# Later loads of input tiles 4 to 7 and later norms in the head of a streaming encoder step

### Which function is being tuned?

```python
def _rmsnorm(x, g):
    xf = x.astype(jnp.float32)
    y = xf * lax.rsqrt(jnp.mean(xf * xf, axis=-1, keepdims=True) + EPS)
    return (y * g.astype(jnp.float32)).astype(x.dtype)

h = _rmsnorm(x, g_pre)
proj = h @ w_in                                   # (b, L, 8 * 1024)
xa, ba, ca, za, xb, zb, ga, gb = jnp.split(proj, cuts, axis=-1)
u = ca * xa
up = jnp.concatenate([conv_hist, u], axis=1)
conv = conv_b + sum(conv_w[k] * up[:, k:k + L] for k in range(CONV_W))
ya = ((ba * conv) * jax.nn.silu(za)) @ w_a_out
# pooled: trailing means of xb over windows of 2, 4, 8, 16; d = pooled - xb
mixed = jnp.einsum('blgc,gcd->blgd', d, w_grp).reshape(b, L, D_POOL) * pool_scale
yb = (mixed * jax.nn.silu(zb)) @ w_b_out
m = jax.nn.sigmoid(ga) * ya + jax.nn.sigmoid(gb) * yb ; o = m @ w_o
x1 = x + _rmsnorm(o, g_post)
out = x1 + (p[i] @ w_ple) * jax.nn.sigmoid(x1 @ w_pgate)
```

### Which lines change?

The row `g_pre` is issued by ScalarE at the start of the program and no longer by SyncE ahead of the tiles. Tile 4's load waits for ring slot 0 (before: for tile 3), tile 5's for slot 1 (before: slot 0), tile 6's and tile 7's for slot 4 (before: slots 2 and 3). The norm of tile 4 moves from ahead of BA into the hook `conv`, that of tile 5 from hook `xa` to hook `v`; the loads of tiles 6 and 7 move along with tile 4's. On TensorE the order after BA was ZA, transpose 4, XB, transpose 5, ZB; it is ZA, three warming matmuls, XB, transpose 4, ZB, transpose 5. Two of `p1`'s pieces (XA and CA, 256 rows each) become four of 128 rows.

```diff
-        def load_gpre():
-            OP('sp', lambda e, d: d(e.dma_start(out=gpost_bc[0:1, :], in_=g_pre[0:1, :])), writes=[res("gpost")], dma="ld_gpost")
+        OP('act', lambda e, d: d(e.dma_start(out=gpost_bc[0:1, :], in_=g_pre[0:1, :])), writes=[res("gpost")], dma="ld_gpost")
...
-        after = {4: res("land3"), 5: ring_res[0], 6: ring_res[2], 7: ring_res[3]}
+        after = {4: ring_res[0], 5: ring_res[1], 6: ring_res[4], 7: ring_res[4]}
...
-        seq(load_gpre, ld[0], ld[1], ld[2], ld[3], setup_vec, spread_gpre,
+        seq(ld[0], ld[1], ld[2], ld[3], setup_vec, spread_gpre,
...
-            part(p0, 0, 256, S_XA), tr[3], hc[3], part(p0, 0, 256, S_CA), part(p0, 256, 512, S_XA, S_CA),
-            sq[4], rt[4], dd[4], ld[6], ld[7], part(p0, 0, 512, S_BA))()
+            part(p0, 0, 256, S_XA), tr[3], hc[3], part(p0, 0, 256, S_CA), part(p0, 256, 512, S_XA, S_CA), part(p0, 0, 512, S_BA))()
         phase1_unit(0, sb_info[0], 0, k0, pre_banks=list(range(6)), between={
-            'xa': seq(sq[5], rt[5], load_section, load_section),
-            'u': seq(dd[5], part(p0, 0, 512, S_ZA), tr[4], part(p0, 0, 512, S_XB), tr[5]),
-            'conv': seq(hc[4], hc[5], part(p0, 0, 512, S_ZB)),
-            'win': seq(sq[6], load_section, load_section, rt[6], part(p1, 512, 768, *secs[:5]))})
+            'u': part(p0, 0, 512, S_ZA),
+            'conv': seq(sq[4], rt[4], load_section, load_section, dd[4], ld[6], ld[7], warm(3), part(p0, 0, 512, S_XB), tr[4], part(p0, 0, 512, S_ZB)),
+            'v': seq(hc[4], sq[5], rt[5], load_section, load_section, dd[5]),
+            'xb': seq(tr[5], part(p1, 512, 640, S_XA, S_CA)),
+            'win': seq(hc[5], part(p1, 640, 768, S_XA, S_CA), part(p1, 512, 768, S_BA, S_ZA, S_XB), sq[6], rt[6], load_section, load_section)})
         seq(dd[6], tr[6], hc[6], part(p1, 512, 768, S_ZB), part(p1, 768, 896, *secs[:3]),
-            sq[7], rt[7], load_section, load_section, dd[7], tr[7], hc[7], part(p1, 768, 896, *secs[3:]), part(p1, 896, 1024, *secs))()
+            sq[7], rt[7], dd[7], tr[7], hc[7], part(p1, 768, 896, *secs[3:]), part(p1, 896, 1024, *secs))()
```

### What did one profiled run look like?

One profiled execution on the slowest core, in us unless ns is written; L12 is line 12 of the kernel. 1 busy time (PEld: TensorE's weight loads), 2 busy tenths in 40 slices (PEclk: granted clock), 3 DMA queues, 4 the chain that ended last, 5 costly groups with the idle time before them and its releaser, 6 DMA issues.

```text
span 774.6 us, 13466 instructions; the slowest of 8 cores (771.6 to 774.6 us)
## 1 busy us (share of the span) xinstructions
PE 759.0 (98%) x4226; PEld 375.2 (48%) x4226; DVE 340.0 (44%) x533; ACT 260.0 (34%) x458; POOL 322.6 (42%) x466
## 2 busy tenths in 40 slices
PE   7899999999999999999999999999999999999996
PEld 3564444444444444444555455554555555554443
DVE  5554544453421111699545545455452212115534
ACT  4432223323233311555333233233331121225553
POOL 4343345546634433354432243554653323113452
PEclk9999999999999999999999999999999999999999
DMA  8897789655997768374265237542375543002432
GB/s 183 173 146 113 110 120 141 96 81 84 198 186 148 119 114 189 82 251 158 82 83 76 36 56 111 82 69 37 61 147 76 84 67 55 1 1 76 143 110 108
DMA packets 36838, 82.39 MB, mean 106 GB/s; under 512 B 4250, under 2 KB 5539, under 8 KB 36772
## 3 DMA queue, kind: packets, MB, share of 16 engines
q0 software_dynamic: 26960, 48.31, 42.6%
q1 hardware_dynamic: 9812, 33.24, 13.2%
HBM read 120.57 MB, written 9.27 MB: 168 GB/s over the span
## 4 chain that ended last, share of the span: by engine, by line
PE 94%; DMA 2%; DVE 1%; ACT 1%; issue 1%; SPq 0%; POOL 0%; DVEq 0%; ACTq 0%; POOLq 0%
PE ps L603 43%; PE ps L767 30%; PE ps L823 8%; PE ps L877 6%; PE ps L573 2%; PE ps L726 2%; PE ps L888 2%; DMA ring<-w_in 1%; DMA arena<-xp 1%; PE ps L861 1%; DVE hb L900 0%; PE ps L446 0%; ACT hb L428 0%; PE ps L922 0%; DVE hT L513 0%
## 5 line engine op out<-in xcount | busy, mean ns | idle before, releaser
L603 PE MATMUL ps<-hT,ring 128*128 128x512 bf16 (+1 forms) x1824 | 335.2, 345 | 0.0
L603 PEld LDWEIGHTS ps<-hT,ring 128*128 128x128 bf16 x1824 | 162.1, 98 | 168.7
L767 PE MATMUL ps<-hT,ring 128*128 128x512 bf16 (+1 forms) x640 | 124.2, 347 | 0.0
L318 POOL DMA_DIRECT2D ring<-w_in x128 | 69.9, 546 | 86.9 <-PE ps L603 60.7
L789 DVE TENSOR_TENSOR arena<-ps,arena 128x512 f32<-128x512 f32 (+1 forms) x40 | 24.5, 611 | 149.0 <-PE ps L767 109.0
L797 POOL TENSOR_TENSOR mT<-arena 128x512 bf16<-128x512 f32 (+1 forms) x40 | 44.4, 1110 | 102.8 <-DVE arena L793 102.2
L767 PEld LDWEIGHTS ps<-hT,ring 128*128 128x128 bf16 x640 | 57.6, 98 | 60.3
L682 POOL TENSOR_TENSOR arena<-XB 128x526 f32<-128x526 f32 (+1 forms) x40 | 39.6, 991 | 107.3 <-ACT XB L660 98.1
L904 POOL TENSOR_TENSOR arena<-hb,arena 128x512 f32<-128x512 f32 x30 | 50.9, 1697 | 40.7 <-DVE hb L900 39.4
L779 ACT ACTIVATE arena<-ps 128x512 f32<-128x512 f32 (+1 forms) x40 | 21.3, 533 | 134.1 <-PE ps L767 134.1
L767 PE MATMUL ps<-vT,ring 128*128 128x512 bf16 (+1 forms) x320 | 65.4, 347 | 0.0
(11 more groups left out here) (94 smaller groups left out, 738.3 us busy)
## 6 DMA issues: line engine op xcount, KB each, us to landing
ring<-w_in POOLq DMA_DIRECT2D x128, 256.0 KB, 5.7
arena<-xp SPq DMA_DIRECT2D x32, 512.0 KB, 6.1
yp<-arena SPq DMA_DIRECT2D x16, 512.0 KB, 2.9
ring<-w_a_out POOLq DMA_DIRECT2D x16, 256.0 KB, 5.7
ring<-w_b_out POOLq DMA_DIRECT2D x16, 256.0 KB, 5.9
wo_sb<-w_o POOLq DMA_DIRECT2D x8, 256.0 KB, 5.5
wpg_sb<-w_pgate POOLq DMA_DIRECT2D x8, 256.0 KB, 5.1
U<-xT SPq DMA_DIRECT2D x3, 512.0 KB, 4.6
```

What stands on the lines that cost most here:

```text
L318: OP('pool', lambda e, d: d(e.dma_start(out=ring[:, slot, :, :], in_=ring_seq[i])), reads=list(after), writes=[ring_res[slot]], dma=f"ring ...
L603: ins = e.matmul(bank(bi)[:, 0:N], lhsT=sl[:, kk, :], rhs=hT[:, kk, k.rel:k.rel + N], start=(kk == 0), stop=(kk == 7))
L767: ins = e.matmul(bank(bi)[:, 0:N], lhsT=sl[:, kk, :], rhs=act[:, kk, k.rel:k.rel + N], start=(kk == 0), stop=(kk == 7))
```

### How long did it take before?

| what | before |
|---|---|
| time, median of 3 runs | 776.52 us (775.77 to 777.36) |
| the profiled execution's own time | 776.15 us |
| its span (slowest core, core 4) | 774.6 us |
| spans of the eight cores | 774.3, 771.9, 772.0, 772.8, 774.6, 772.3, 771.6, 772.6 us |
| PE busy | 759.0 us (98% of the span) |
| DVE, ACT, POOL busy | 340.0, 260.0, 322.6 us |

### What happened to the run time?

Change in run time: +0.36%.

The changed kernel takes 778.99 us (median of 9 runs) against 775.84 us for the kernel before (median of 9 runs). The ratio is 1.0036, with a 95% interval of 1.0026 to 1.0047: it is slower by about 2.8 us. One of the nine executions of each kernel fell into a slower state of the chip (882.47 and 845.20 us); all ratios, and the medians and spans under the experiments, leave such executions out. The profiled execution took 778.23 us, and its slowest core has a span of 776.5 us (before: 774.6 us).

The account below looks back on a forecast made before the run. TensorE is fed without pause from 44.35 us, so the head decides. Core 4: 1.3 + 1.8 + 0.4 - 0.75 is 2.7 us; others about 1; 0.5 taken back; slowest core 1.9 us earlier: 774.6 us, range 772.5 to 776.9.

Parts of the forecast that it names:

- The weights of ZA come earlier: In the head, ZA's weight section lands one to two microseconds earlier; core 4's idle time falls from 2.29 to perhaps 1 us.
- 0.4 us from the start: At the start of the head, the missing issue ahead of tile 0 gives another 0.4 us.
- The clock stays up, worth 1.8 us: On core 4 after ZA's wait, the granted clock probably no longer drops to 0.50, saving some 1.8 us.
- 0.5 us taken back for late tiles: Tiles 4, 6 and 7 land later, some 3.5 us from landing to transpose; 0.5 us deducted for a wait there.
- The way to the other side: Tiles 4 or 6 late, TensorE stands 2 us ahead of their transposes, clock 0.50: about 778.5 us; slower by over 0.2%: 0.11.
- The warming matmuls at about 0.65 us: Three warming matmuls added on TensorE in the head cost about 0.65 us.

### Why was the prediction wrong?

The forecast was 774.6 us, 1.9 us faster; the kernel took 778.99 us and is 2.8 us slower. The main cause: the tiles now come too late for their transposes, and TensorE waits 2.2 us a core for scaled tiles, where it waited under 0.1 us before. This has two parts. The later loads cost 0.20%: with only the four loads' waits put back as before, the ratio to the kernel before fell from 1.0036 to 1.0016; and the new waits alone, in the old order, cost 0.25%. The other 0.16% come with the new order, and, by the spans of the cores, about half of them is one stretched instruction: with GpSimd's window add (the first add of the trailing means) also kept off the scaling of tile 5 on VectorE, the ratio was 1.0012 (1.0000 to 1.0024), and the later cores of the pairs ended at 773.88 instead of 774.69 us, with 773.41 us in the kernel before. By the ratios alone (1.0016 and 1.0012) this second part can't be told from noise, and what is left of the loss was not traced further.

- **The weights of ZA come earlier, and TensorE's wait for them shrinks: right in direction, too large on the core that it was worked out for.** On average over eight cores the idle time for the weights of ZA, XB and ZB fell from 1.60 to 0.52 us. On the core that waited longest (core 4), 1.3 us was forecast. Its wait ahead of ZA fell from 2.29 to 1.65 us, and with a new wait of 0.51 us ahead of XB only 0.13 us of idling went away. ZA does start there at 22.68 instead of 24.38 us, but 1.05 us of that came from the work ahead of the wait.
- **0.4 us from the start: about right on average.** The block that begins with the second half of XA starts 0.37 us earlier on average over seven cores (18.30 to 17.94 us; on the eighth it is not told apart from its neighbour in the trace). The cores scatter widely around that: core 4 gained 1.05 us and cores 0 and 3 lost 0.69 and 0.55 us, so one profile of each kernel does not prove the size.
- **The clock stays up, worth 1.8 us: failed.** On core 4 the granted clock falls to 0.51 at 32 to 34 us, behind a stand of 2.03 us ahead of transpose 5; on core 6 eight matmuls of ZB take 3.07 instead of 1.89 us behind a stand of 2.69 us ahead of transpose 4. The stand moved, and the low clock moved with it. On other cores a stand of 2.03 us left the clock at 1.00, so the drop is no sure price of one.
- **0.5 us taken back for late tiles: the term that sank the sum.** TensorE's waits for scaled tiles grew by 2.1 us a core (17.67 less 0.71 us over eight cores). About 1.0 us of it goes with the later loads: with their waits put back, the 17.67 us fell to 9.80 us. The 9.80 us, all ahead of transpose 5, belong to the new order. The prediction looked at each transfer's own way and not at the transfer engines' idle time that the new waits make: with tiles 6 and 7 behind slot 4, their share fell from 1.04 to 0.73 at 24 to 27 us (with the old waits in the same order it was 1.03), and the square of tile 7 starts at 35.35 us on average, against 33.52 us with the old waits in the same order. What was not moved in that stretch had to be moved later.
- **Transpose 5 was not looked at at all: a wait put at nothing, and the largest single one (1.45 us a core).** In the new order its tile is scaled only behind the copy of transpose 4 on VectorE, and TensorE has just ZB to do meanwhile, about 1.7 us. The copy and the scaling take 0.69 and 1.28 us, so little slack was left even on paper. Then GpSimd's first window add falls into the scaling and stretches it to 2.24 us on average, up to 2.85 us. Made to wait for the scaling, the add leaves it at 1.28 us on every core, and TensorE's wait falls to about 0.46 us on six of the eight. Moving the scaling ahead of the copy gained nothing: VectorE then stood idle ahead of it, and on six cores the add still stretched it.
- **The way to the other side was named, and priced at 778.5 us:** tiles 4 or 6 land late, TensorE stands 2 us and the clock falls. The time is close to what was measured (778.99 us), at a chance of 0.11 that was far too low, and such stands did occur (2.69 us ahead of transpose 4 on core 6, 1.58 us ahead of transpose 6 on core 0). But they are the smaller part: 11.61 of the 17.67 us stand ahead of transpose 5, which this way did not name, so its number is close partly by luck. The margins were thin from the start. From the square of a landed tile to its transpose the traces show 3.85 us where 3.5 us was assumed (24.48 to 28.33 us on core 6), and in the kernel before, on core 5, tile 6 was scaled only 0.15 us ahead of its transpose (tile 4: 2.4 us).
- **The warming matmuls at about 0.65 us: right.** Where XB's weights are there, XB starts 0.64 to 0.81 us after the first of them (23.27 to 23.92 us on core 5). On core 4 they are followed by 0.51 us of waiting for weights. Where the next weights are late they fill a wait that would be there anyway; their share was not measured by itself.

The slowest core sets the time, and this hides single repairs. Keeping the window add off the scaling in the changed kernel took 1.05 us from the earlier cores of the pairs and nothing from the later ones, where tile 6 or 7 was the next thing missing (3.90 us of waiting on one core). With the loads' waits put back, the same edit took 0.81 us from the later cores too.

On the stretched scaling the Trainium skill, page "SBUF — State Buffer", section "Who interferes with whom", says that a VectorE instruction with two SBUF inputs contends with a GpSimd instruction that reads SBUF. The trace agrees: the scaling reads the tile and the row of `g_pre` from SBUF, and takes 2.85 us beside the add and 1.28 us without it. The same section says: "Issue order, not op shape, decides who blocks." Here, on core 1, the scaling began at 27.20 us and the add at 27.87 us, yet the add took 1.09 us, nearly its 1.06 us alone, and the scaling was the one stretched; so on this point the measurement differs from the page. On core 5, though, the scaling took 1.93 us and the add 2.09 us, so both can pay. And with the scaling moved ahead of the copy, on cores 0 and 3, the scaling again began first (by 0.50 us), kept its 1.28 us, and the add took 1.71 us, as the page has it. Who pays is thus not told by the start times of these traces.

### What carries over to other kernels?

Where the transfer engines are full, as in this head, a load that is held back for another has to be moved later. Ask whether the engines have something else to move until the wait is lifted, and read their share in the stretch after it. Before a norm is moved back, add up its chain on the other engines (here copy, scaling, transpose) against the work that TensorE has left, and look which instruction of GpSimd will now run beside it. Where the slowest of several cores sets the time, look at all the cores: a repair that helps half of them and leaves the others shows as no gain.

### What did the runs show of the hardware?

The cores go in pairs. In the changed kernel cores 0 and 1 differ by 2.89 us on average over the executions, 2 and 3 by 3.41, 4 and 5 by 3.66, 6 and 7 by 3.25 us, and which one is the later changes from execution to execution: within a pair the spans move against each other (correlations -0.65, -0.91, -0.63, -0.74). Over 19 executions of the kernel before they are -0.47 to -0.73 within the pairs, and between cores of different pairs -0.39 to 0.46, about 0 on average. The gap of a pair was 2.04 us in the kernel before, 3.31 us in the changed one, and 4.48 us with the window add made to wait; the old waits of the loads brought it down to 1.62 us. Two cores thus seem to compete for the same bandwidth in the head, and late loads make the loser's tiles later still. That they compete for the memory was not tried by itself. The Trainium skill, page "HBM Reference", section "Specifications (TRN2)", states that the two cores of a domain share its bandwidth, and these spans fit that.

A scaling on VectorE of 1.28 us took up to 2.85 us beside a GpSimd add of 1.09 us: the loss of 1.57 us is more than the add's whole length. GpSimd's issue of two section loads beside the scaling, 28.06 to 29.17 us on core 1, left it at 1.28 us.
